# The key bias of eight attention heads inside the product of the low query part

## The edit

The bias rows move into the rows of a key-side tile that meet the unused rows of `fq_lo`. There are two such tiles, for even and for odd heads. In each, the head's own 64 rows get a copy of the key's high part, by GpSimd, one unit ahead; the other 64 rows hold the bias rows for good. The other rows of `fq_lo` hold `sel` in place of zeros. The product with `sel` is dropped, so a half of a head takes two products of 512 columns. `odd_side` takes the place of `key_bias`; `even_side` lies where `rstd_rows` was and is filled when the last key is made. The odd head of each pair is scored first. The two pairs of memory keys share one raw buffer.

```diff
+FOX_ORDER = (1, 0, 3, 2, 5, 4, 7, 6)
+UNITS = [("fox", h) for h in FOX_ORDER] + [("swa", kv) for kv in range(2)] + [("mem", 0)]
...
+                if (b, h) == (1, 0):
+                    self.add("stage", 0)
...
         self.add("x_read")
+        self.add("stage_bias")
+        self.add("stage", 1)
...
         self.add("score", u)
         self.add("max", u)
+        if 1 <= u < HEADS - 1:
+            self.add("stage", u + 1)
...
@@ ScalarE @@
             elif kind == "mem_rows":
                 g, = a
                 act.wait_ge(rows_done, 3)
-                copy(rstd_rows[:, 0:N_MEM], acc[:, g % ACC, 0:N_MEM], acc_freed[g % ACC])
+                act.wait_ge(k_lo_done, 8)
+                copy(mem_rows, acc[:, g % ACC, 0:N_MEM], acc_freed[g % ACC])
...
@@ VectorE @@
-        dve.memset(f32(fq_lo[:]), 0.0)
...
+                    dve.wait_ge(small_loaded, 16)
+                    for odd in range(2):
+                        other = slice(HD * (1 - odd), HD * (2 - odd))
+                        dve.tensor_copy(fq_lo[other, odd::2, :],
+                                        const("sel")[other, odd::2].unsqueeze(2).to_broadcast([HD, HEADS // 2, P]))
...
+                if pair:
+                    dve.wait_ge(km_lo_done, pair)
...
@@ GpSimd @@
+            if kind == "stage_bias":
+
+                pool.wait_ge(bias_ready, 1)
+                pool.wait_ge(k_hi_done, 8)
+                pool.wait_ge(mem_scaled, 2)
+                pool.tensor_copy(even_side[HD:2 * HD, :], odd_side[0:HD, :]).then_inc(even_bias, 1)
+                pool.wait_ge(even_bias, 1)
+            elif kind == "stage":
+                u, = a
+                n = UNITS[u][1]
+                own = slice(HD * (n % 2), HD * (n % 2 + 1))
+                pool.wait_ge(k_hi_done, 2 * (n // 2) + 2)
+                if u == 0:
+                    pool.wait_ge(rooted, NB)
+                    pool.wait_ge(bias_cleared, 1)
+                if u >= 2:
+                    pool.wait_ge(scored, u - 1)
+                    pool.wait_ge(sk_rope, 4)
+                    pool.wait_ge(sq_rope, 4)
+                if pool_splits:
+                    pool.wait_ge(w_lo_pool, pool_splits)
+                pool.tensor_copy((even_side, odd_side)[n % 2][own, :], fk[own, n, :]).then_inc(staged, 1)
+                pool.wait_ge(staged, u + 1)
...
@@ PE @@
-                if n == 0:
+                if u == 0:
                     pe.wait_ge(turn_lo, made("fq"))
-                    pe.wait_ge(k_lo_done, 8)
                     pe.wait_ge(bias_ready, 1)
-                    pe.wait_ge(ready, 5)
+                    pe.wait_ge(ready, 4)
+                pe.wait_ge(k_lo_done, 2 * (n // 2) + 2)
+                pe.wait_ge(staged, u + 1)
+                side = (even_side, odd_side)[n % 2]
                 for h in range(2):
                     cut = slice(HALF * h, HALF * (h + 1))
 
                     pe.matmul(wide[:, h, :], fq_hi[:, n, :], fk[:, n, cut], start=True, stop=False)
-                    pe.matmul(wide[:, h, :], fq_lo[:, n, :], fk[:, n, cut], start=False, stop=False)
-
-                    mm = pe.matmul(wide[:, h, :], sel[:, n:n + 1].to_broadcast([P, P]), key_bias[:, cut], start=False, stop=(h == 0))
+                    mm = pe.matmul(wide[:, h, :], fq_lo[:, n, :], side[:, cut], start=False, stop=(h == 0))
                 mm = pe.matmul(wide[:, 1, HALF - P:HALF], ident_r[:], tri_r[:], start=False, stop=True)
```

More of the change, by code:

```diff
@@ L65 @@
 SCALE = {"fox": HD ** -0.5, "swa": HD ** -0.5, "mem": MD ** -0.5}
-UNITS = [("fox", h) for h in range(HEADS)] + [("swa", kv) for kv in range(2)] + [("mem", 0)]
+FOX_ORDER = (1, 0, 3, 2, 5, 4, 7, 6)
+UNITS = [("fox", h) for h in FOX_ORDER] + [("swa", kv) for kv in range(2)] + [("mem", 0)]
 BRANCHES = ("fox", "swa", "mem")
@@ L415, in build_program @@
     heads_places = [RAW_SLOTS + HEADS + n for n in range(len(HEADS_FROM))]
-    opened = {("w", w): RAW_SLOTS + head for head, w in enumerate(KEYS_FROM)}
+    opened = {("w", w): RAW_SLOTS + head for head, w in zip(FOX_ORDER, KEYS_FROM)}
     opened.update({("w", w): at for w, at in zip(HEADS_FROM, heads_places)})
@@ L461, in build_program @@
     queries = ExitStack()
-    rstd_rows = sb("rstd_rows", [P, S], on=queries)
-    key_bias = sb("key_bias", [P, S], F32R, on=queries)
-    sel = sb("sel", [P, HEADS], F32R, on=queries)
+    norm_rows = ExitStack()
+    rstd_rows = sb("rstd_rows", [P, S], on=norm_rows)
+    norm_rows.close()
+    even_side = sb("even_side", [P, S], F32R, on=queries)
+    odd_side = sb("odd_side", [P, S], F32R, on=queries)
     q_nat = sb("q_nat", [P, HALF], on=queries)
@@ L468, in build_program @@
     k_raw = sb("k_raw", [P, 2, HALF], on=queries)
+    mem_rows = k_raw[:, 1, 0:N_MEM]
     queries.close()
@@ L566, in build_program @@
     wf_hi_done, wf_ready = sem("wf_hi_done"), sem("wf_ready")
+    staged, even_bias = sem("staged"), sem("even_bias")
     flog_done, flog_low, z_scaled = (sem(n) for n in ("flog_done", "flog_low", "z_scaled"))
@@ L754, in _ @@
             elif slots[n] >= RAW_SLOTS:
-                sp.wait_ge(scored, slots[n] - RAW_SLOTS + 1)
+                sp.wait_ge(scored, FOX_ORDER.index(slots[n] - RAW_SLOTS) + 1)
             source = {"w": d["weights"], "x_nat": d["x_rows"], "mem_t": d["mem_blocks"], "mem_nat": d["mem_rows"]}[kind]
@@ L799, in _ @@
                     copy(band_r[:], const_early("band")[:, ::CHUNK], ready)
-                    copy(sel[:], const("sel"), ready)
                     act.wait_ge(wf_ready, 1)
@@ L828, in _ @@
                 act.wait_ge(bias_cleared, 1)
-                copy(key_bias[0:HEADS, :], f_z[:], bias_hi_done)
+                copy(odd_side[0:HEADS, :], f_z[:], bias_hi_done)
             elif kind == "q_keep":
@@ L946, in _ @@
                 act.wait_ge(*freed(g))
-                copy(km_hi[:, 2 * pair:2 * pair + 2, :].rearrange("p a n -> p (a n)"), k_raw[:, pair, :], km_hi_done)
+                copy(km_hi[:, 2 * pair:2 * pair + 2, :].rearrange("p a n -> p (a n)"), k_raw[:, 0, :], km_hi_done)
             elif kind == "memv_keep":
@@ L1000, in _ @@
         dve.memset(f32(wf[:]), 0.0).then_inc(wf_ready, 1)
-        dve.memset(f32(key_bias[:]), 0.0).then_inc(bias_cleared, 1)
-        dve.memset(f32(fq_lo[:]), 0.0)
+        dve.memset(f32(odd_side[:]), 0.0).then_inc(bias_cleared, 1)
         for kind, *a in steps:
@@ L1050, in _ @@
                 dve.wait_ge(bias_hi_done, 1)
-                low(key_bias[32:32 + HEADS, :], f_z[:], key_bias[0:HEADS, :], bias_ready)
+                low(odd_side[32:32 + HEADS, :], f_z[:], odd_side[0:HEADS, :], bias_ready)
             elif kind == "k_keep":
@@ L1175, in _ @@
                 dve.wait_ge(*freed(plan.mem_rows))
-                dve.tensor_tensor(k_raw[:, pair, :].rearrange("p (a n) -> p a n", a=2),
+                if pair:
+                    dve.wait_ge(km_lo_done, pair)
+                dve.tensor_tensor(k_raw[:, 0, :].rearrange("p (a n) -> p a n", a=2),
                                   bank(g).rearrange("p (a n) -> p a n", a=2),
-                                  rstd_rows[:, 0:N_MEM].unsqueeze(1).to_broadcast([P, 2, N_MEM]), ALU.mult)\
+                                  mem_rows.unsqueeze(1).to_broadcast([P, 2, N_MEM]), ALU.mult)\
                     .then_inc(acc_freed[g % ACC], 1)
@@ L1181, in _ @@
                 cut = slice(2 * pair, 2 * pair + 2)
-                low(km_lo[:, cut, :].rearrange("p a n -> p (a n)"), k_raw[:, pair, :],
+                low(km_lo[:, cut, :].rearrange("p a n -> p (a n)"), k_raw[:, 0, :],
                     km_hi[:, cut, :].rearrange("p a n -> p (a n)"), km_lo_done)
@@ L1273, in _ @@
         low_half, high_half = slice(0, HD // 2), slice(HD // 2, HD)
+        pool_splits = 0
         pool.memset(minus_half[:], -0.5).then_inc(half_set, 1)
@@ L1277, in _ @@
         for kind, *a in steps:
-            if kind == "split":
+            if kind == "stage_bias":
[20 more added lines that the diff above has]
+                pool.wait_ge(staged, u + 1)
+            elif kind == "split":
                 w, = a
                 if by_pool(w):
+                    pool_splits += 1
                     pool.wait_ge(w_hi_ready, w + 1)
```

## The computation

```python
sc = jnp.einsum('bqhd,bkhd->bhqk', qi, k).astype(jnp.float32) * scale
bias = cqi[..., :, None] - cum_k[:, :, None, :]
sc = jnp.where(mask[None, None], sc + bias, -jnp.inf)
p = jax.nn.softmax(sc, axis=-1)
```

## The kernel as it stood

| | before |
|---|---|
| time, median of 3 runs | 385.09 us (384.83 to 385.22) |
| profiled execution | 384.63 us, span of its slowest core 382.8 us |
| PE busy | 361.6 us (94%) |
| VectorE (DVE) busy | 300.5 us (78%) |
| ScalarE (ACT) busy | 255.6 us (67%) |
| GpSimd (POOL) busy | 60.8 us (16%) |
| chain that ended last | PE 55%, DVE 26%, ACT 7%, issue 7%, DMA 4% |
| granted PE clock, 60 to 340 us | 1.00 |

### Profiler output for the unedited kernel

One profiled execution on the slowest core, in us unless ns is written; L12 is line 12 of the kernel. 1 busy time (PEld: TensorE's weight loads), 2 busy tenths in 40 slices (PEclk: granted clock), 3 DMA queues, 4 the chain that ended last, 5 costly groups with the idle time before them and its releaser, 6 DMA issues.

```text
span 382.8 us, 4878 instructions; the slowest of 8 cores (380.2 to 382.8 us)
## 1 busy us (share of the span) xinstructions
PE 361.6 (94%) x1738; PEld 293.4 (77%) x1738; DVE 300.5 (78%) x349; ACT 255.6 (67%) x365; POOL 60.8 (16%) x60
## 2 busy tenths in 40 slices
PE   7799999999999879999999999998989999999993
PEld 7588878888888678988777777866777888888872
DVE  4745623845786977877799999999989998899893
ACT  3557623745545987867767897574779767777771
POOL 1557500000050440000233008000220000000001
PEclk9899999999999999999999999999999999999998
DMA  7999710740341486544859999999999999999601
GB/s 188 310 333 329 265 58 0 243 143 0 110 155 65 121 280 214 211 164 166 279 190 286 230 334 343 329 344 330 324 331 332 341 326 316 341 343 338 222 1 55
DMA packets 25544, 88.91 MB, mean 232 GB/s; under 512 B 3240, under 2 KB 3496, under 8 KB 25512
## 3 DMA queue, kind: packets, MB, share of 16 engines
q1 hardware_dynamic: 24368, 84.93, 68.2%
q10 hardware_dynamic: 1152, 3.67, 3.2%
HBM read 88.06 MB, written 0.52 MB: 231 GB/s over the span
## 4 chain that ended last, share of the span: by engine, by line
PE 55%; DVE 26%; ACT 7%; issue 7%; DMA 4%; POOL 0%; SPq 0%; DVEq 0%; POOLq 0%; ACTq 0%
DVE w_lo L987 12%; PE acc L1448 8%; PE acc L1454 8%; PE acc L1451 7%; PE acc L1502 4%; PE acc L1496 4%; PE acc L1499 4%; PE wide L1431 3%; PE wide L1430 3%; PE wide L1436 3%; PE turn_ps L1546 3%; DVE fk L1062 2%; ACT fk L846 2%; DMA x_in<-in_x_blocks 2%; ACT w_hi L768 2%
## 5 line engine op out<-in xcount | busy, mean ns | idle before, releaser
L987 DVE TENSOR_TENSOR w_lo<-raw,w_hi 128x1024 fp32r<-128x1024 f32 x54 | 68.3, 1282 | 12.8 <-ACT w_hi L768 12.4
L987 DVE TENSOR_TENSOR w_lo<-raw_keys,w_hi 128x1024 fp32r<-128x1024 f32 x49 | 63.4, 1318 | 4.2 <-ACT w_hi L768 3.5
L768 ACT ACTIVATE w_hi<-raw 128x1024 fp32r<-128x1024 f32 x56 | 57.6, 1055 | 4.4 <-DMA raw<-in_weights 4.3
L768 ACT ACTIVATE w_hi<-raw_keys 128x1024 fp32r<-128x1024 f32 x50 | 51.5, 1057 | 0.6 <-PE acc L1454 0.6
L987 DVE TENSOR_TENSOR w_lo<-raw_heads,w_hi 128x1024 fp32r<-128x1024 f32 x24 | 28.2, 1218 | 1.3 <-ACT w_hi L768 1.1
L1448 PE MATMUL acc<-w_hi,hT_hi 128*128 128x512 f32 x88 | 28.7, 407 | 0.0
L1454 PE MATMUL acc<-w_lo,hT_hi 128*128 128x512 f32 x88 | 27.7, 396 | 0.0
L1451 PE MATMUL acc<-w_hi,hT_lo 128*128 128x512 f32 x84 | 26.5, 396 | 0.0
L399 PE MATMUL acc<-xg,w_hi 128*128 128x512 f32 x64 | 25.6, 399 | 0.0
L401 PE MATMUL acc<-xg,w_lo 128*128 128x512 f32 x64 | 25.2, 394 | 0.0
L400 PE MATMUL acc<-xg,w_hi 128*128 128x512 f32 x64 | 25.1, 392 | 0.0
(11 more groups left out here) (240 smaller groups left out, 863.9 us busy)
## 6 DMA issues: line engine op xcount, KB each, us to landing
raw<-in_weights SPq DMA_DIRECT2D x56, 512.0 KB, 8.7
raw_keys<-in_weights SPq DMA_DIRECT2D x50, 512.0 KB, 17.4
raw_heads<-in_weights SPq DMA_DIRECT2D x24, 512.0 KB, 17.5
raw_tail<-in_weights SPq DMA_DIRECT2D x10, 512.0 KB, 17.0
raw<-in_x_rows SPq DMA_DIRECT2D x8, 512.0 KB, 13.1
x_in<-in_x_blocks SPq DMA_DIRECT2D x5, 512.0 KB, 14.4
x_in<-in_x_blocks SPq DMA_DIRECT2D x6, 256.0 KB, 9.5
gates<-in_b_branch ACTq DMA_DIRECT2D x3, 512.0 KB, 7.6
```

The costliest lines, as they stand in the source:

```text
L768: act.activation(out, in_, ACT.Copy).then_inc(signal, 1)
L987: dve.tensor_tensor(out, whole, f32(high), ALU.subtract).then_inc(signal, 1)
```

## On the chip

The kernel now needs 1.3% more time.

| | before | after |
|---|---|---|
| time | 385.15 us, median of 4 runs | 389.63 us, median of 4 runs |
| ratio after / before | | 1.0133, 95% interval 1.0098 to 1.0168 |
| profiled execution | 384.63 us, slowest core 382.8 us | 389.45 us, slowest core 387.6 us |
| PE busy | 361.6 us | 363.4 us, with 16 products fewer |
| GpSimd busy | 60.8 us | 77.3 us |

The kernel became slower: by 1.3% in the ratio, which compares mean times, and by 4.5 us from median to median. All eight cores of the profiled executions show it: their spans lie between 380.2 and 382.8 us before and between 385.8 and 387.6 us after. The busy times in the table are those of the slowest core. As a mean over the eight cores the PE is busy 362.2 us before and 362.4 us after, although it issues 16 products fewer, which took 0.23 us each: it runs more of them at the lower clock.

What follows compares the result with a forecast made beforehand. The prediction took the PE to set the pace in only part of the attention, scores from 149 us on. Terms -2.3 + 1.3 + 0.1 = -0.9 us took 385.1 to 384.2 us, range 382.4 to 386.2.

Steps and rivals of the forecast that it cites:

- The saving: Five heads scored from 149.2 to 176.7 us, PE-limited: two products of 0.233 us dropped per head, gaining 2.3 us.
- that GpSimd would have each copy done in time: GpSimd's nine new 64x1024 copies: estimated 1.1 us each, priced through VectorE, with no term for PE waiting on them.
- the early copies: Bias and second head's copies from 123.9 us: delay VectorE's fk, w_lo, mem_lo and the weight transfer, 1.3 us lost.
- The later copies: Five copies where VectorE is busy 24.7 of 32 us: about 1 us lost to each, 0.1 us counted.
- the first score would start earlier and bring nothing: First score waits for two key halves in place of eight: costs or brings nothing on the path.
- The rival named in the forecast: Copies stall VectorE 1.5 us each, making it the limit up to 180 us: 386.4 us; chance of slower 0.21.
- The end shifted with the last score: Stages after 200 us shift with the sum, -0.9 us, their transfers being released by the same order of work.

## Looking back

### Why the prediction was wrong

The forecast was 384.2 us, within 382.4 to 386.2 us; measured were 389.63 us.

**The saving.** The forecast took 2.3 us for five heads scored where the PE is the limit, at 0.47 us each. In the traces the distance from the third score to the eighth fell from 36.04 to 33.96 us, so 2.1 us came. With a third product of the same size put back into each half of a head, four heads took 1.6 us more again, at full clock. This term was nearly right, with 0.4 us a head.

**The step that failed: that GpSimd would have each copy done in time.** Of GpSimd's nine copies the sum priced seven, two early ones and five later ones, and these only by what they take from VectorE. The copies for the first and the third head were in no term; the first cost nothing, the third did. The forecast did not ask what stands ahead of a copy in GpSimd's queue. The third head's copy needs nothing later than the first head's score at 123 us, but the program puts it behind the rotation of the windowed queries. That rotation waits for ScalarE's `q_nat`, at 139.3 us, and takes 4.7 us; the copy ran from 144.8 to 146.6 us, and the PE waited 4.0 us for it. In the kernel before the PE has no wait for GpSimd in this stretch. This cost 3.3 us. The copy alone put ahead of the rotation brought the second and third score from 10.7 us apart to 7.3 us, as before, and the median core's span from 386.3 to 383.95 us.

**The second failed step: the early copies, right in kind, too small in size and with the wrong path.** The forecast had 1.3 us for the bias copy and the second head's copy, which start with the last key part and meet VectorE. VectorE's four entries there (the last `fk` pair, then `w_lo`, `mem_lo` and `w_lo`) took 9.0 us in place of 6.2, 2.8 us more. The forecast followed the weight transfer that the memory keys' split releases. What the chain follows instead is VectorE's own queue: behind the four stands the maximum of the first head's scores, it starts 2.8 us later, and the exponentials and the second head's score wait for it. From the last key part to the second score it takes 12.0 us after and 9.2 us before on every core; with these two copies away the four took 6.2 us again, the distance was 9.2 us again, and the median core's span fell from 386.3 to 384.25 us. The second score starts 3.2 us later in all, since the last key part itself starts 0.3 us later.

The trace agrees with what the Trainium skill says under SBUF — State Buffer, in the section Who interferes with whom: a VectorE instruction with two SBUF inputs contends with a GpSimd instruction that reads SBUF. The copies took 1.37 to 1.39 us there, and 1.04 us at 156.5 us, while a VectorE product that reads one of its inputs from PSUM ran beside it in its usual 0.69 us.

**The clock.** The late low part also left the PE idle for 2.3 to 3.2 us. The PE was busy 1.6 of 5 us on one core and was then granted 0.53 in the next 5 us, where the second head's products started 0.43 us apart, not 0.23. This did not move the second score, which comes 12.0 us after the last key part on every core, whatever its clock. The clock does count once the third head is scored. In the kernel after the fourth score follows the third by 7.2 us on the two cores whose clock stayed full there and by 8.2 to 8.4 us on the six where it fell again behind the wait for GpSimd; in the kernel before it is 8.2 us on four cores at full clock and 8.6 to 8.8 us on four where it fell once. So the clock costs about 1 us there after and 0.6 us before; this is read from the cores of one execution each, no run was made for it, and it lies within the sum below.

**The later copies.** The forecast gave them 0.1 us, with about 1 us lost to each of five on VectorE. From 148 to 180 us VectorE was busy 26.0 us in place of 24.7, so 1.3 us for all of them and not 5; the PE stayed busy (31.97 of 32 us), and the kernel won time there. That they cost the path next to nothing was right.

**The rest.** That the first score would start earlier and bring nothing was right: it started 1.3 us earlier, and the second did not. The rival named in the forecast, 386.4 us by VectorE becoming the limit up to 180 us, did not happen either. The end shifted with the last score, as forecast: +4.4 us at the eighth score, +4.35 us in the median core's span (386.3 and 381.95 us).

**The main cause, outright:** 4.4 us later at the eighth score is +3.2 us at the second head (early copies on GpSimd that slow VectorE, and with it the maximum that the second head waits for), +3.3 us at the third (its copy queued on GpSimd behind the rotation), -0.5 us to the fourth and -1.6 us to the eighth. The forecast was -0.9 us, 5.3 us away: 3.3 us of that are the third head's copy, 1.9 us the early copies, and 0.1 us the rest. With both causes removed (the second head's copy left out and the bias copy put later, the third's put ahead) the kernel's median core took 380.5 and 381.0 us in two runs, below the 381.95 us of the kernel before.

### What to carry to other kernels

An engine that is 16% busy can still be late: before work is given to it, walk its queue in program order and look at what each instruction ahead of the new one waits for. Put a copy that feeds the PE where its inputs are ready and ahead of anything that waits for a later stage. Price a copy on GpSimd by the VectorE instructions it meets and by everything that stands behind them in VectorE's queue. And do not take the PE's longest wait for the loss: here a wait of 3.2 us for a split ran beside the path, and the chain went through the maximum and the exponentials. A wait can still be paid through the clock, here about 1 us on six of eight cores.

### What was not expected of the hardware

The same copy of 64x1024 on GpSimd took from 1.03 to 1.82 us: 1.03 or 1.04 us in four of nine cases on core 1, 1.37 to 1.39 us for the two early ones, and 1.82 us for the third head's. In the kernel before, the first product of the windowed keys' rotation began 1.46 us after the start of VectorE's `mem_lo` and took 1.49 us, while `mem_lo` kept its 2.35 us. In the kernel after it began 0.04 us before `mem_lo` and took 0.74 us; the next two products took 2.84 us for 1.86, and `mem_lo` took 3.19 us. So with the two engines' starts moved against each other by 1.5 us, both lost time and not GpSimd alone. And the PE's clock fell within one stretch of 5 us in which the PE was busy 1.6 us, in a kernel whose PE is 94% busy over the span. It fell with less idle time too: on core 1 of the kernel before it was 0.66 from 140 to 145 us, with the PE busy 3.2 us in the 5 us before.
